# Head-norm of the mixer output issued one tile ahead, with two normalised-output buffers, own layer-norm scratch, and the affine part on GpSimd

## The diff under test

The tile's work is split in two functions. `headnorm(i)` writes one of two buffers `ybf_q`; `out_ln(i)` holds the transposes, the matmuls, the residual, the layer-norm and the store. `headnorm(i + 1)` is issued ahead of `out_ln(i)`. The layer-norm of this stage gets its own small statistics tiles (`st1`, `mv1`, `rs1`), and its two multiply and add passes by `ln1_g` and `ln1_b` go to GpSimd instead of VectorE (`aff="pool"`). The loads of tiles 0 and 1 are issued before the loop, those of tile i + 2 behind the store of tile i. `zt` and `yT` keep one buffer. The last layer-norm of the ConvFFN stage calls the same helper with the shared tiles, as before.

```diff
@@ -493,9 +493,11 @@
     rstd = sb("rstd", [128, 8]); t_rstd = T("rstd")
     PB7b = PB[7].bitcast(BF16)
 
-    def rstd_of(n):
-        p.op("act", lambda e: e.activation(out=rstd[:, 0:n], in_=mv[:, 0:n, 1], func=AF.Ln, bias=EPS), reads=[t_mv], writes=[t_rstd])
-        p.op("act", lambda e: e.activation(out=rstd[:, 0:n], in_=rstd[:, 0:n], func=AF.Exp, scale=-0.5), reads=[t_rstd], writes=[t_rstd])
+    def rstd_of(n, mv_=None, t_mv_=None, rstd_=None, t_rstd_=None):
+        mv_ = mv if mv_ is None else mv_; t_mv_ = t_mv if t_mv_ is None else t_mv_
+        rstd_ = rstd if rstd_ is None else rstd_; t_rstd_ = t_rstd if t_rstd_ is None else t_rstd_
+        p.op("act", lambda e: e.activation(out=rstd_[:, 0:n], in_=mv_[:, 0:n, 1], func=AF.Ln, bias=EPS), reads=[t_mv_], writes=[t_rstd_])
+        p.op("act", lambda e: e.activation(out=rstd_[:, 0:n], in_=rstd_[:, 0:n], func=AF.Exp, scale=-0.5), reads=[t_rstd_], writes=[t_rstd_])
 
     def gelu_from_psum(pb, tpb, dst, tdst):
         p.op("act", lambda e: e.activation(out=t1, in_=pb[:], func=AF.Square), reads=[tpb], writes=[t_t1])
@@ -733,10 +735,11 @@
     yab = xf(4096, 1024); zt = xf(5120, 1024); ogt = xf(6144, 512)
     diag = yab
     YB = A_X + 2 * 6656
-    ybf = ARENA[:, YB:YB + 1024]; yT = ARENA[:, YB + 1024:YB + 2048].rearrange("p (a b) -> p a b", a=8)
+    ybf_q = [ARENA[:, YB:YB + 1024], ARENA[:, A_X + 2 * 6144:A_X + 2 * 6144 + 1024]]
+    yT = ARENA[:, YB + 1024:YB + 2048].rearrange("p (a b) -> p a b", a=8)
     t_mng = T("mng"); t_ln1g = T("ln1g"); t_ln1b = T("ln1b"); t_g1bc = T("g1bc"); t_yab = T("yab"); t_zt = T("zt")
-    t_ogt = T("ogt"); t_diag = t_yab; t_ybf = T("ybf"); t_yT = T("yT")
-    x_new = [t_mng, t_ln1g, t_ln1b, t_g1bc, t_yab, t_zt, t_ogt, t_ybf, t_yT]
+    t_ogt = T("ogt"); t_diag = t_yab; t_ybf_q = [T("ybf0"), T("ybf1")]; t_yT = T("yT")
+    x_new = [t_mng, t_ln1g, t_ln1b, t_g1bc, t_yab, t_zt, t_ogt, t_yT] + t_ybf_q
     fence = sb("fence", [128, 1])
     p.op("dve", lambda e: e.memset(fence[:], 0.0), writes=x_old + x_new)
     p.op("sp", lambda e: e.dma_start(out=mng, in_=mng_d.partition_broadcast(128)), writes=[t_mng], dma=t_mng)
@@ -759,13 +762,14 @@
     bcast_row(16, g1bc, t_g1bc, t_diag, diag)
     PB6b = PB[6].bitcast(BF16)
 
-    def layer_norm_store(z, tz, g_ap, tg, b_ap, tb, dst_d, extra_w=(), aff="pool"):
+    def layer_norm_store(z, tz, g_ap, tg, b_ap, tb, dst_d, extra_w=(), aff="pool", priv=None):
+        st_, t_st_, mv_, t_mv_, rs_, t_rs_ = priv if priv is not None else (stats, t_stats, mv, t_mv, rstd, t_rstd)
         for c in range(2):
-            p.op("dve", lambda e, c=c: e.bn_stats(out=stats[:, c, :], in_=z[:, c * 512:(c + 1) * 512]), reads=[tz], writes=[t_stats])
-        p.op("dve", lambda e: e.bn_aggr(out=mv[:, 0, :], in_=stats[:, 0:2, :]), reads=[t_stats], writes=[t_mv])
-        rstd_of(1)
-        p.op("dve", lambda e: e.tensor_scalar(out=z, in0=z, scalar1=mv[:, 0, 0:1], scalar2=rstd[:, 0:1], op0=ALU.subtract, op1=ALU.mult),
-             reads=[tz, t_mv, t_rstd], writes=[tz])
+            p.op("dve", lambda e, c=c: e.bn_stats(out=st_[:, c, :], in_=z[:, c * 512:(c + 1) * 512]), reads=[tz], writes=[t_st_])
+        p.op("dve", lambda e: e.bn_aggr(out=mv_[:, 0, :], in_=st_[:, 0:2, :]), reads=[t_st_], writes=[t_mv_])
+        rstd_of(1, mv_, t_mv_, rs_, t_rs_)
+        p.op("dve", lambda e: e.tensor_scalar(out=z, in0=z, scalar1=mv_[:, 0, 0:1], scalar2=rs_[:, 0:1], op0=ALU.subtract, op1=ALU.mult),
+             reads=[tz, t_mv_, t_rs_], writes=[tz])
         p.op(aff, lambda e: e.tensor_tensor(out=z, in0=z, in1=g_ap, op=ALU.mult), reads=[tz, tg], writes=[tz])
         p.op(aff, lambda e: e.tensor_tensor(out=z, in0=z, in1=b_ap, op=ALU.add), reads=[tz, tb], writes=[tz])
         return p.op("sp", lambda e: e.dma_start(out=dst_d, in_=z), reads=[tz], writes=list(extra_w), dma=tz)
@@ -780,7 +784,7 @@
         p.op("sp", lambda e: e.dma_start(out=ya_in[s2][:], in_=ya_d[i]), reads=[t_yad[i]], writes=[t_ya_in[s2]], dma=t_ya_in[s2])
         p.op("sp", lambda e: e.dma_start(out=og_in[s2][:], in_=og_d[i]), reads=[t_ogd[i]], writes=[t_og_in[s2]], dma=t_og_in[s2])
 
-    def mixer_out_tile(i):
+    def headnorm(i):
         s2 = i % 2
         src = [(ya_in[s2][:, g * 128:(g + 1) * 128], t_ya_in[s2]) for g in range(4)] + [(H[:, i, g * 128:(g + 1) * 128], t_H[i]) for g in range(4)]
         for g in range(8):
@@ -792,11 +796,17 @@
             p.op("dve", lambda e, g=g: e.tensor_scalar(out=yab[:, g * 128:(g + 1) * 128], in0=src[g][0],
                                                        scalar1=mv[:, g, 0:1], scalar2=rstd[:, g:g + 1], op0=ALU.subtract, op1=ALU.mult),
                  reads=[src[g][1], t_mv, t_rstd], writes=[t_yab])
-        p.op("dve", lambda e: e.tensor_tensor(out=ybf[:, 0:512], in0=yab[:, 0:512], in1=mng[:, 0:512], op=ALU.mult), reads=[t_yab, t_mng], writes=[t_ybf])
+        p.op("dve", lambda e: e.tensor_tensor(out=ybf_q[s2][:, 0:512], in0=yab[:, 0:512], in1=mng[:, 0:512], op=ALU.mult), reads=[t_yab, t_mng], writes=[t_ybf_q[s2]])
         p.op("dve", lambda e: e.tensor_tensor(out=yab[:, 512:1024], in0=yab[:, 512:1024], in1=mng[:, 512:1024], op=ALU.mult), reads=[t_yab, t_mng], writes=[t_yab])
-        p.op("dve", lambda e: e.tensor_tensor(out=ybf[:, 512:1024], in0=yab[:, 512:1024], in1=og_in[s2][:], op=ALU.mult), reads=[t_yab, t_og_in[s2]], writes=[t_ybf])
+        p.op("dve", lambda e: e.tensor_tensor(out=ybf_q[s2][:, 512:1024], in0=yab[:, 512:1024], in1=og_in[s2][:], op=ALU.mult), reads=[t_yab, t_og_in[s2]], writes=[t_ybf_q[s2]])
+
+    st1 = sb("st1", [128, 2, 6]); mv1 = sb("mv1", [128, 1, 2]); rs1 = sb("rs1", [128, 1])
+    ln1priv = (st1, T("st1"), mv1, T("mv1"), rs1, T("rs1"))
+
+    def out_ln(i):
+        s2 = i % 2
         for k in range(8):
-            p.op("pe", lambda e, k=k: e.transpose(PB6b[:, k * 128:(k + 1) * 128], ybf[:, k * 128:(k + 1) * 128], identb), reads=[t_ybf, t_cstb], writes=[PT[6]])
+            p.op("pe", lambda e, k=k: e.transpose(PB6b[:, k * 128:(k + 1) * 128], ybf_q[s2][:, k * 128:(k + 1) * 128], identb), reads=[t_ybf_q[s2], t_cstb], writes=[PT[6]])
         p.op("act", lambda e: e.activation(out=yT.rearrange("p a b -> p (a b)"), in_=PB6b[:, 0:1024], func=AF.Copy), reads=[PT[6]], writes=[t_yT])
         for hlf in range(2):
             for k in range(8):
@@ -807,13 +817,18 @@
         p.op("dve", lambda e: e.scalar_tensor_tensor(out=zt, in0=xt[s2][:], scalar=ALPHA, in1=zt, op0=ALU.mult, op1=ALU.add),
              reads=[t_xt[s2], t_zt], writes=[t_zt])
         dst = out_d[i * 128:(i + 1) * 128, :] if DBG == "X1" else x1s_d[i * 128:(i + 1) * 128, :]
-        return layer_norm_store(zt, t_zt, ln1g, t_ln1g, ln1b, t_ln1b, dst, extra_w=[t_x1[i]], aff="dve")
+        return layer_norm_store(zt, t_zt, ln1g, t_ln1g, ln1b, t_ln1b, dst, extra_w=[t_x1[i]], aff="pool", priv=ln1priv)
 
     mixer_loads(0)
+    if NT > 1:
+        mixer_loads(1)
+    headnorm(0)
     for i in range(NT):
         if i + 1 < NT:
-            mixer_loads(i + 1)
-        o = mixer_out_tile(i)
+            headnorm(i + 1)
+        o = out_ln(i)
+        if i + 2 < NT:
+            mixer_loads(i + 2)
     if DBG == "X1":
         return nc, p
```

## The computation

```python
def mixer_out(y_a, h_b, o_pre, norm_g, w_out):      # y_a: gMLP branch, h_b: mLSTM branch
    y = head_norm(concatenate([y_a, h_b], -1), norm_g)          # 8 groups of 128 features
    y = concatenate([y[..., :512], y[..., 512:] * sigmoid(o_pre)], -1)
    return einsum('blw,wd->bld', y, w_out)                      # 1024 x 1024
...
x = layer_norm(ALPHA * x + g1 * mixer_out(ya, hb, o_pre, mix_norm_g, w_out), ln1_g, ln1_b)
f_x = conv_ffn(x * (1 + sc2) + sh2, w_up, ffn_conv_w, ffn_conv_b, w_down, rows)
x = layer_norm(ALPHA * x + g2 * f_x, ln2_g, ln2_b)
```

## Baseline

| | us |
|---|---|
| time before, median of 2 runs (lowest, highest) | 3242.13 (3202.35, 3281.91) |
| the profiled execution's own time | 3202.24 |
| its span, slowest core (all cores) | 3200.7 (3173.2 to 3200.7) |
| busy over the span: TensorE, VectorE, ScalarE, GpSimd | 1625.1, 1294.0, 1109.7, 206.5 |
| in 2100 to 2240 us (mixer output): TensorE, VectorE, ScalarE, GpSimd | 33.16, 77.84, 9.24, 0.00 |
| granted TensorE clock, whole span; 2100 to 2240 us; 2440 to 3200 us | 0.713; 0.59; 0.85 |

### Profiler output for the unedited kernel

How to read it: one execution, slowest core, us unless ns; L and a number is a source line. 1 busy time by engine, 2 the same in 40 slices (tenths; PEclk the granted TensorE clock), 3 DMA queues, 4 the chain that set the end, 5 groups by cost and what they waited for, 6 DMA issues and landing times.

```text
span 3200.7 us, 35427 instructions; the slowest of 8 cores (3173.2 to 3200.7 us)
## 1 busy us (share of the span) xinstructions
PE 1625.1 (51%) x9446; PEld 925.3 (29%) x9446; DVE 1294.0 (40%) x3292; ACT 1109.7 (35%) x2514; POOL 206.5 (6%) x167
## 2 busy tenths in 40 slices
PE   4733594692793344344443322222121677777775
PEld 0111252341441222222222211111001454455453
DVE  0012113113113333343344564555551466666666
ACT  0022453553545333333333630000001344444443
POOL 0111100101000000000000000000000011111111
PEclk9866796795895666566665555665565788888888
DMA  9800120110210011111112005311115100000000
GB/s 213 208 24 24 46 70 1 57 59 1 66 40 7 30 40 38 39 32 35 37 33 50 1 1 131 80 52 59 59 46 125 31 27 27 27 27 27 27 14 14
DMA packets 74861, 154.26 MB, mean 48 GB/s; under 512 B 27805, under 2 KB 27933, under 8 KB 73642
## 3 DMA queue, kind: packets, MB, share of 16 engines
q1 hardware_dynamic: 62842, 126.86, 12.3%
q0 software_dynamic: 11824, 25.15, 4.9%
HBM read 147.78 MB, written 29.36 MB: 55 GB/s over the span
## 4 chain that ended last, share of the span: by engine, by line
PE 28%; DVE 27%; issue 15%; ACT 14%; DMA 9%; POOL 3%; DVEq 2%; SPq 1%; ACTq 1%; POOLq 0%
PE pball L439 9%; DVE s_tcv L892 5%; PE pball L446 3%; DMA s_arena<-w_ada 3%; PE pball L519 3%; PE pball L803 3%; ACT s_tcv L890 3%; DVE s_tcv L894 3%; DVE s_arena L574 3%; PE pball L322 2%; POOL s_arena L419 2%; PE pball L275 2%; DMA s_xt<-x 2%; DVEq L128 2%; DMA s_arena<-w_up 1%
## 5 line engine op out<-in xcount | busy, mean ns | idle before, releaser
L327 ACT ACTIVATE s_arena<-pball,s_mod 128x128 bf16<-128x128 f32 x544 | 249.7, 461 | 137.0 <-PE pball L322 88.5
L439 PE MATMUL pball<-s_arena 128*128 128x512 bf16 x1248 | 288.9, 390 | 7.6 <-ACT s_arena L327 6.7
L906 PE MATMUL pball<-s_arena 128*128 128x512 bf16 x672 | 179.9, 391 | 122.0 <-DVE s_arena L898 101.0
L890 ACT ACTIVATE s_tcv<-pball,s_fcb,s_fcw 128x256 f32<-128x256 f32 x336 | 184.3, 556 | 80.3 <-PE pball L878 74.4
L444 DVE TENSOR_TENSOR s_arena<-pball,s_arena 128x512 bf16<-128x512 f32 x52 | 36.0, 692 | 426.8 <-ACT s_arena L443 329.5
L878 PE MATMUL pball<-s_arena 128*128 128x256 bf16 x1344 | 174.6, 288 | 64.7 <-DMA s_arena<-w_up 40.9
L892 DVE SCALAR_TENSOR_TENSOR s_tcv<-pball,s_fcw,s_tcv 128x252 f32<-128x252 f32 x336 | 159.6, 475 | 98.9 <-ACT s_tcv L890 94.3
L878 PE MATMUL pball<-s_pa,s_arena 128*128 128x256 bf16 x1344 | 174.0, 287 | 30.4 <-ACT s_pa L864 30.4
L799 PE MATMUL pball<-s_cstb,s_arena 128*128 128x128 bf16 x128 | 16.2, 306 | 334.3 <-DVE s_arena L797 334.3
L894 DVE SCALAR_TENSOR_TENSOR s_tcv<-pball,s_fcw,s_tcv 128x252 f32<-128x252 f32 x336 | 161.2, 480 | 36.9 <-DVE s_tcv L892 2.3
L878 PEld LDWEIGHTS pball<-s_arena 128*128 128x128 bf16 x1344 | 138.7, 103 | 105.7 <-issue 68.0
(11 more groups left out here) (177 smaller groups left out, 2555.4 us busy)
## 6 DMA issues: line engine op xcount, KB each, us to landing
s_arena<-w_ada SPq DMA_DIRECT2D x12, 2048.0 KB, 16.6
s_xt<-xo SPq DMA_DIRECT2D x48, 512.0 KB
s_xt<-x SPq DMA_DIRECT2D x32, 512.0 KB
s_arena<-w_up POOLq DMA_DIRECT2D x8, 1344.0 KB, 11.3
x1s<-s_arena SPq DMA_DIRECT2D x16, 512.0 KB, 3.0
s_arena<-w_in POOLq DMA_DIRECT2D x8, 772.0 KB, 11.9
s_arena<-w_down POOLq DMA_DIRECT2D x21, 256.0 KB, 3.8
ya_s<-s_arena SPq DMA_DIRECT2D x16, 256.0 KB, 2.0
```

The lines of the kernel that those rows point to most:

```text
L327: p.op("act", lambda e, k=k, k4=k4, pbk=pbk: e.activation(out=hT[:, k, col0:col0 + nrows], in_=PB[pbk][:, k4 * 128:k4 * 128 + nrows], func ...
L439: p.op("pe", lambda e, i=i, j=j, k=k, n=n: e.matmul(PB[2][:], lhsT=hT[:, k, i * 128 + j:i * 128 + j + 128], rhs=Wk[:, j, k, :], start=(n = ...
L890: p.op("act", lambda e, ch=ch, Pv=Pv, tb=tb: e.activation(out=tcv[tb][:], in_=Pv, func=AF.Identity, bias=fcb[:, ch:ch + 1], scale=fcw[:, c ...
L906: p.op("pe", lambda e, tt=tt, hlf=hlf, bk=bk: e.matmul(PB[bk][:], lhsT=gTf[par][:, tt * 128:(tt + 1) * 128], rhs=w_dn[:, fc, hlf * 512:(hl ...
```

## Measured

Run time went up by 1.4%.

The changed kernel takes 3244.42 us (median of 7 runs, 3242.29 to 3248.42) against 3202.8 us of the kernel before (median of 6 runs, 3196.38 to 3281.91): 1.0139 times as long, 95% interval 1.0124 to 1.0153. It is slower by 1.4%. Some executions of these kernels run slow, at a lower granted clock on one die or both where the clock is on record; the ratios and intervals leave them out (two of those six), the medians don't.

A forecast was written before the change was run, and what follows sets the result against it. The prediction took a store-to-load chain of about 29.8 us a tile, plus a start held by GpSimd's weight loads, to bound the stage, ending near 2481 instead of 2425 us; 3202 + 56 to 62 gave 3261 us, range 3238 to 3295.

The forecast's parts named there:

- the wait of VectorE for TensorE: Mixer tile: VectorE's 5.90 us wait for TensorE and ScalarE would be hidden under the next head-norm.
- a longer wait: Mixer tile: headnorm(i+2) would wait for loads queued behind tile i's store, making a tile longer than before.
- The steady tile: Mixer output stage: VectorE, GpSimd passes, store and x issue, and ya landing form one loop of about 29.8 us a tile.
- VectorE's part: Mixer tile: head-norm 12.1 us plus about 6.7 us up to the end of the normalisation, 18.8 us together.
- GpSimd's two passes with handovers: Mixer tile: two affine passes at 2.35 us each and handovers add about 5.1 us to the loop.
- the landing: Mixer tile: 4.8 us until the ya tile lands, the last part of the loop.
- tile 0 would wait for GpSimd's weight loads: Start of the mixer output stage: weight loads hold GpSimd until 2044.2 us, so tile 0's affine cannot begin before then.
- where 3 had been allowed for: Start of the stage: with fewer tile loads beside them, the weight loads may end some 3 us sooner.
- The last tile: Tile 15 needs about 23 us: wait for the single zt buffer, its own 7.2 us, GpSimd and store.
- The ConvFFN stage: Stage behind the mixer output stage: only shifted in time.
- 56 to 62: Growth in us added to 3202 us; the stage was put to end near 2481 us instead of 2425.
- the last step: Whole kernel: the mixer output stage's growth of 56 to 62 us added to 3202 us, near 3261 us.

## Review

### Why the prediction was right

The forecast was a slowdown of about 58 us, to 3261 us, in a range of 3238 to 3295, with "within 2%" as the likeliest outcome. The kernel took 3244.4 us, slower by 1.4%.

**The main cause.** The loads of tile i+2 were placed in SyncE's queue behind the store of tile i, and the head-norm that reads them is the next thing VectorE does. VectorE's own work of a tile fell to 18.5 to 19.3 us, but it then waited 10.8 us on average for GpSimd's two passes, the store's issue and the landing of the load. With the ya and gate loads alone moved ahead of the store the kernel took 3110.1 us, 0.9707 of the kernel before, and the stage 374.8 us instead of 529.4. That run keeps the pipelining, the two buffers and the affine passes on GpSimd, so none of these makes it slower than the kernel before; GpSimd's weight loads still cost it a wait of 44.6 us at the start. What the order of the queue costs is some 10.9 us at each of 13 tiles; it swallows all that the change gains there.

**Where the 50 us arise.** On the slowest cores, from the stage's entry to the store of tile 1 the kernel before takes 75.7 us and the changed one 129.4: 53.8 more. The next 13 tiles take 371.9 and 382.7 us: 10.8 more, 29.4 us a tile instead of 28.6. From the store of tile 14 to the end it is 32.2 and 17.2 us: 15.0 less, since head-norm 15 is already done. Sum: 49.6 us, on a stage of 479.7. The runs split it further (one core of each, us from the stage's entry to the store of tile 1; 13 tiles, in brackets one of them; from the store of tile 14 to the end; the stage):

| | start | 13 tiles | end | stage |
|---|---|---|---|---|
| kernel before | 75.7 | 371.9 (28.6) | 32.2 | 479.7 |
| changed kernel | 129.4 | 382.7 (29.4) | 17.2 | 529.3 |
| changed, ya and gate loads ahead of the store | 119.0 | 240.9 (18.5) | 17.3 | 377.1 |
| changed, affine passes on VectorE | 85.2 | 356.7 (27.4) | 15.0 | 456.9 |
| changed, those of tiles 0 and 1 on VectorE | 83.2 | 387.5 (29.8) | 17.1 | 487.8 |
| before, affine passes on GpSimd | 113.3 | 337.4 (26.0) | 29.4 | 480.1 |

The start is long, 113 to 129 us, in every run that gives tile 0's passes to GpSimd, in either order of the loads, and 76 to 85 us in the others: that is the wait for GpSimd's weight loads. The order of the loads decides most of what a later tile takes. Most of the slowdown needs both: with the ya and gate loads ahead of the store the kernel is at 0.9707 of the kernel before, with tiles 0 and 1 on VectorE at 1.0047 instead of 1.0139.

**Point by point.**

- That the wait of VectorE for TensorE would vanish was right: over the stage it fell from 121.3 to 6.8 us.
- That a longer wait would replace it was right: 211.4 us over the stage for the ya loads, in 15 waits: 19.1 and 52.0 us at the start, and 13 waits of 10.8 us on average.
- The steady tile was put at 29.8 us and took 29.4. VectorE's part was put at 18.8 us and took 18.7; half a microsecond of it had been taken off without a reason, and in the two tiles read the part from the product's first read to the end of the normalisation took 7.3 and 6.2 us. GpSimd's two passes with handovers were put at 5.1 us and took 5.0; the landing was put at 4.8 us and took 4.4 in the tile read above. The tile was too long by 0.35 us, 13 times: 4.5 us.
- That tile 0 would wait for GpSimd's weight loads was right. With tiles 0 and 1 alone kept on VectorE the stage was 44 us shorter and the kernel took 1.0047 times the kernel before instead of 1.0139. The weight loads ended 5 us sooner than before, counted from the stage's entry (94.4 us instead of 99.4), where 3 had been allowed for: 2 us.
- The last tile was put at about 23 us and took 22.2: 0.8 us.
- The ConvFFN stage was only shifted, as forecast: 775.2 us instead of 774.9 in the mean of the cores.
- The sum was too high by 17 us. The three terms above are 7 us. Another 3 us is that the steps gave 56 us and the forecast took the middle of "56 to 62", of which nothing gave the upper end. The rest, in the two profiled executions, is the last step: the stage's growth was added to the profiled core that was slowest before. That core had entered the stage at 1944.8 us, the others at 1921.8 to 1933.7, for reasons ahead of the change. In the changed kernel the slowest core entered at 1937.3. So the slowest span grew by 42.7 us while the stage grew by 49.5 on the mean core. This offset of 7.5 us belongs to that pair of executions: over 17 others of the kernel before the mean core's span was 3187.9 us, over 8 of the changed one 3235.8, 48 us more, and the time lay 11 and 10 us above it. The last few microseconds of the miss therefore stay open.

**Was GpSimd the wrong engine?** Not by itself. With only the affine passes moved, in the kernel before, the time was 3200.47 us, 1.0008 of before: tile 1 waited 44.6 us at the start, and 13 tiles were together 34.5 us shorter. In the changed kernel the same passes lie on the chain from store to load; putting them back on VectorE gave 3171.97 us, 0.9896 of before, though VectorE then works 2.45 us more per tile. The Trainium skill, page "GPSIMD Engine Reference", section "3.1 Elementwise — side-by-side cycle accounting", puts an fp32 addition of two tensors, 2048 elements long, on GpSimd at 1.96 times VectorE's time. The traces come near it at 1024 elements, with 2339 ns against 1226 ns, 1.91 times. Whether that factor costs anything was decided by what stood behind the passes in SyncE's queue.

**Why the load waits at all.** In the tile shown the x load is issued 0.47 us behind the store (2244.56 after 2244.09). Its buffer had been free since the residual was added, some 9 us earlier (the L817 pass ended at 2235.64), and the ya buffer for longer. The Trainium skill, page "DMA: Bandwidth & Descriptors", section "Anatomy of one DMA — SWDGE (gpsimd) path", says that DMA engines don't wait on semaphores and that the wait takes place on the issuing sequencer. SyncE's queue agrees: GpSimd's second pass ended at 2244.02, the store went out at 2244.09, and the three loads behind it followed within 1.8 us.

**Still open.** The run with tiles 0 and 1 on VectorE gained 29 us by the ratios but 44 us in the stage. On the four cores that no offset or lower clock had touched, the time behind the stage was 5 us longer than in the changed kernel; its cause stays open.

### What to carry to other kernels

When a consumer is issued one tile ahead, its loads must move ahead too: look at what stands in front of the load in the issuing engine's queue, and above all at a store that waits for the end of the tile. A pass moved to an idle engine is free only if nothing that the next tile needs waits behind its result, and if that engine is idle at that time, not only on average. Where the time is the slowest core's, read a stage's change on the mean core: the core that is last in one profiled execution may carry an offset from earlier stages, here 7.5 us.

### What the runs showed of the hardware

GpSimd, 6% busy over the whole span before, was not to be had for about 95 us at the start of this stage, with 17 weight loads whose issues take 0.53 us each (about 9 us of work) but each waits for the one ahead to land. Tile traffic beside them moved their end by a few microseconds only. In the mean of the cores the 17 ended 95.4 us behind the stage's entry in the changed kernel and 95.2 with the passes alone moved, where the tiles stood still, and 100.5 in the kernel before and 102.0 with the passes back on VectorE, where they ran on.
